# Down projections of a two-layer decoder step: a 2x2 block product of seven multiplications on part of six of the eight output rows

### Which function is being tuned?

```python
D_FF = ((8 * D_MODEL // 3 + 127) // 128) * 128
...
def swiglu(x, w_gu, w_down):
    gate, up = jnp.split(x @ w_gu, 2, axis=-1)
    return (jax.nn.silu(gate) * up) @ w_down
...
    for l in range(DEPTH):
        n = norm_g[l]
        x = x + 0.5 * rmsnorm(swiglu(rmsnorm(x, n[0]), w1_gu[l], w1_down[l]), n[1])
        m, S_a, S_r = mixer(rmsnorm(x, n[2]), pos, w_in[l], w_a2[l], b_a[l], gn_gla[l], gn_ret[l], w_out[l],
                            s_gla[l], s_ret[l])
        x = x + rmsnorm(m, n[3])
        x = x + 0.5 * rmsnorm(swiglu(rmsnorm(x, n[4]), w2_gu[l], w2_down[l]), n[5])
```

### What does the change do?

For output rows 0 to 5 (three pairs of rows) the first six tiles of h (three pairs) form 2x2 blocks: two rows, two tiles of h, two halves of 272 tokens. Each pair of rows takes these by seven block products (`down_terms`), 63 matmuls in place of 72. The other 16 tiles of a row are taken as before, now in four units of 4 tiles and token halves of 272, and begin with tile 6. Rows 6 and 7 are unchanged. VectorE forms sums of blocks of h (`input_blocks`), their low parts (`input_low`), sums of blocks of the weights (`down_sums`) and the low parts of the seven weight terms; ScalarE makes the high parts of both. VectorE adds the products to the rows' banks. The blocks of `w_down` come in transfers of their own, issued ahead of the fetches of h.

```diff
+    KPAIRS, ROW_PAIRS = 3, 3
+    BK = 2 * KPAIRS
+    BLOCK_KT = [(KF - BK) // UNITS] * UNITS
+    BLOCK_ROWS = 2 * ROW_PAIRS
+    DOWN_ORDER, DOWN_HIGHS = (0, 2, 3, 1, 5, 4, 6), (0, 1, 3, 2, 4, 5, 6)
+    DOWN_BANK, DOWN_SUM_BANK = {0: 4, 2: 5, 4: 6, 3: 7}, {1: 4, 2: 5, 3: 6, 4: 7}
+    BLOCK_BEHIND = (UNITS, 2, 2)
...
-                    k0 = sum(DOWN_KT[:u])
-                    sp.dma_start(raw[:, u, 0:DOWN_KT[u], :],
-                                 w_down[l, k0 * P:(k0 + DOWN_KT[u]) * P, 0:P].rearrange("(k p) m -> p k m", p=P))\
+                    k0 = BK + sum(BLOCK_KT[:u])
+                    sp.dma_start(raw[:, u, 0:BLOCK_KT[u], :],
+                                 w_down[l, k0 * P:(k0 + BLOCK_KT[u]) * P, 0:P].rearrange("(k p) m -> p k m", p=P))\
                         .then_inc(raw_ready[u], 16)
...
+            def down_blocks(l, f, r, w_down):
+
+                if r:
+                    sp.wait_ge(down_low.sem, down_low.at(l, down_at(f, r - 1, 6, DOWN_HIGHS)))
+                for kp in range(KPAIRS):
+                    rows = w_down[l, 2 * kp * P:(2 * kp + 2) * P, 2 * r * P:(2 * r + 2) * P]
+                    sp.dma_start(raw[:, kp, BLOCK_KT[kp]:BLOCK_KT[kp] + 4, :].rearrange("p (k r) m -> p k (r m)", k=2),
+                                 rows.rearrange("(k p) m -> p k m", p=P)).then_inc(down_loaded[kp], 16)
...
+                down_blocks(l, f, 0, w_down)
                 for part in range(3):
                     fetch(l, f, part)
...
+                for m in range(1, BLOCK_ROWS):
+                    for u in range(UNITS):
+                        k0 = BK + sum(BLOCK_KT[:u])
+                        unit(l * GROUPS + DOWN[f] + m, u, w_down[l, k0 * P:(k0 + BLOCK_KT[u]) * P, m * P:(m + 1) * P],
+                             BLOCK_KT[u])
+                    if m % 2 == 0:
+                        down_blocks(l, f, m // 2, w_down)
...
-                down_tile(0, 0, before_k=wait_h)
-                down_tile(1, 1)
-                with pe.Fori(1, DOWN_GROUPS // 2 - 1) as i:
-                    for par in range(2):
-
-                        pe.wait_ge(y_read.sem, l * y_read.per + i * 2 + (Y_AT[2 * f] + par - 1))
-                        down_tile(i * 2 + par, par)
+                for r in range(ROW_PAIRS):
+                    for e in range(2):
+                        m = 2 * r + e
+                        if r:
+                            wait(pe, y_read, l, Y_AT[2 * f] + m - 2)
+                        for u in range(UNITS):
+                            if e and u == BLOCK_BEHIND[r]:
+                                down_terms(l, f, r)
+                            row_unit(l, f, m, u, wait_h if m == 0 else None)
+                    if BLOCK_BEHIND[r] == UNITS:
+                        down_terms(l, f, r)
                 wait(pe, y_read, l, Y_AT[2 * f] + KD - 4)
                 down_tile(KD - 2, 0)
                 wait(pe, y_read, l, Y_AT[2 * f] + KD - 3)
                 last_down_tile(l, f)
...
+            def row_unit(l, f, m, u, before_k=None):
+
+                g, p = l * GROUPS + DOWN[f] + m, m % 2
+                for half, h0, n in half_units(BLOCK_KT[u]):
+                    s = split_slot(u, half)
+                    wait_split(g, u, half)
+                    for k in range(h0, h0 + n):
+                        kx = BK + sum(BLOCK_KT[:u]) + k
+                        if before_k:
+                            before_k(kx)
+                        first, last = kx == BK, kx == KF - 1
+                        for i, (w, v, kv) in enumerate(((w_hi, h_hi, kx), (w_hi, h_lo, (kx + LATE) % KF), (w_lo, h_hi, kx))):
+                            for a in range(2):
+                                ends = last and i == 2 and p == 1 and (a == 1 or BLOCK_BEHIND[m // 2] < UNITS)
+                                mm = pe.matmul(row_half(p, a), w[:, s, k - h0, :], v[:, kv, HALVES[a]],
+                                               start=(first and i == 0), stop=ends)
+                    mm.then_inc(split_used[s], 1)
+
+            def down_terms(l, f, r):
+
+                if r == 0:
+                    pe.wait_ge(dt_low.sem, dt_low.at(l, f * KPAIRS + KPAIRS - 1))
+                pe.wait_ge(down_low.sem, down_low.at(l, down_at(f, r, 5, DOWN_HIGHS)))
+                for j in DOWN_ORDER:
+                    if j == 6:
+                        pe.wait_ge(down_low.sem, down_low.at(l, down_at(f, r, 6, DOWN_HIGHS)))
+                    own = j in DOWN_BANK
+                    out = ps[:, DOWN_BANK[j], 0:TH] if own else {1: row_half(0, 0), 5: row_half(0, 1), 6: row_half(1, 0)}[j]
+                    ends = own or j != 6 or BLOCK_BEHIND[r] == UNITS
+                    for kp in range(KPAIRS):
+                        for i, (w, part) in enumerate(((down_hi, 0), (down_hi, 1), (down_lo, 0))):
+                            mm = pe.matmul(out, w[j][:, kp, :], down_input(j, kp, part),
+                                           start=(own and kp == 0 and i == 0), stop=(ends and kp == KPAIRS - 1 and i == 2))
+                    mm.then_inc(down_done.sem, 1)
...
+            def down_term_high(l, f, r, j):
+
+                if j in (0, 1, 6):
+                    for kp in range(KPAIRS):
+                        act.wait_ge(down_loaded[kp], 16 * ((2 * l + f) * ROW_PAIRS + r + 1))
+                else:
+                    act.wait_ge(down_sum.sem, down_sum.at(l, (f * ROW_PAIRS + r) * 4 + (2 if j == 4 else 3)))
+                if j == 6:
+                    act.wait_ge(down_done.sem, down_done.at(l, down_at(f, r, 0, DOWN_ORDER)))
+                act.activation(down_hi[j], down_source(j), ACT.Copy).then_inc(down_high.sem, 1)
+
+            def down_keep(l, f, r):
+
+                act.wait_ge(down_done.sem, down_done.at(l, down_at(f, r, 0, DOWN_ORDER)))
+                act.activation(tmp[:, 0, 0:TH], ps[:, DOWN_BANK[0], 0:TH], ACT.Copy).then_inc(down_kept.sem, 1)
+
+            def row_evict(l, q, m):
+
+                act.wait_ge(row_added.sem, row_added.at(l, q // 2 * BLOCK_ROWS + m))
+                evict(l, q, m)
+
+            def block_rows(l, q, g0):
+
+                f = q // 2
+                for kp in range(KPAIRS):
+                    act.wait_ge(dt_step.sem, dt_step.at(l, (f * KPAIRS + kp) * 5 + 4))
+                    act.activation(dt_part(kp, 0), dt_source(kp), ACT.Copy).then_inc(dt_high.sem, 1)
+                for r in range(ROW_PAIRS):
+                    if r:
+                        for u in (2, 3):
+                            split_high(g0 + 2 * r, u, BLOCK_KT)
+                    for j in DOWN_HIGHS[0:NTERM - 1]:
+                        down_term_high(l, f, r, j)
+                    for u in range(UNITS):
+                        split_high(g0 + 2 * r + 1, u, BLOCK_KT)
+                    if r == 0:
+                        for u in (0, 1):
+                            split_high(g0 + 2, u, BLOCK_KT)
+                    down_keep(l, f, r)
+                    down_term_high(l, f, r, 6)
+                    row_evict(l, q, 2 * r)
+                    if r == 1:
+                        for u in (0, 1):
+                            split_high(g0 + 4, u, BLOCK_KT)
+                    if r + 1 < ROW_PAIRS:
+                        row_evict(l, q, 2 * r + 1)
...
+                if q != 1:
+                    block_rows(l, q, g0)
...
+            def input_blocks(l, f, kp):
+
+                at, x4 = (f * KPAIRS + kp) * 5, dt_source(kp)
+                k = 2 * kp
+                wait(dve, h_ready, l, f * KF + KF - 1)
+                dve.tensor_tensor(x4.rearrange("p (k h) t -> p k h t", k=2),
+                                  h_hi[:, k:k + 2, :].bitcast(F32).rearrange("p k (h t) -> p k h t", h=2),
+                                  h_lo[:, k + LATE:k + LATE + 2, :].bitcast(F32).rearrange("p k (h t) -> p k h t", h=2),
+                                  ALU.add).then_inc(dt_step.sem, 1)
+                dve.wait_ge(dt_step.sem, dt_step.at(l, at))
+                dve.tensor_tensor(x4[:, 0, :], x4[:, 1, :], x4[:, 0, :], ALU.subtract).then_inc(dt_step.sem, 1)
+                dve.wait_ge(dt_step.sem, dt_step.at(l, at + 1))
+                dve.tensor_tensor(x4[:, 1, :], x4[:, 3, :], x4[:, 1, :], ALU.subtract).then_inc(dt_step.sem, 1)
+                dve.wait_ge(dt_step.sem, dt_step.at(l, at + 2))
+                dve.tensor_tensor(x4[:, 3, :], x4[:, 3, :], x4[:, 0, :], ALU.subtract).then_inc(dt_step.sem, 1)
+                dve.wait_ge(dt_step.sem, dt_step.at(l, at + 3))
+                dve.tensor_tensor(x4[:, 2, :], x4[:, 2, :], x4[:, 3, :], ALU.subtract).then_inc(dt_step.sem, 1)
+
+            def input_low(l, f, kp):
+
+                dve.wait_ge(dt_high.sem, dt_high.at(l, f * KPAIRS + kp))
+                dve.tensor_tensor(dt_part(kp, 1), dt_source(kp), dt_part(kp, 0).bitcast(F32), ALU.subtract)\
+                   .then_inc(dt_low.sem, 1)
+
+            def down_sums(l, f, r):
+
+                at = (f * ROW_PAIRS + r) * 4
```

(152 more changed lines are left out.)

### Where does the old version spend its time?

How to read it: one execution, slowest core, us unless ns; L and a number is a source line. 1 busy time by engine, 2 the same in 40 slices (tenths; PEclk the granted TensorE clock), 3 DMA queues, 4 the chain that set the end, 5 groups by cost and what they waited for, 6 DMA issues and landing times.

```text
span 2136.9 us, 43020 instructions
## 1 busy us (share of the span) xinstructions
PE 2104.0 (98%) x17095; PEld 2077.9 (97%) x17095; DVE 1294.9 (61%) x1995; ACT 958.8 (45%) x1743; POOL 860.3 (40%) x708
## 2 busy tenths in 40 slices
PE   8999999999999999999999999999999999999998
PEld 8999999999989999999999999999999899999998
DVE  5888700587368888840188884007863788888202
ACT  5455433442354555443355554234424554554333
POOL 3433444443315433344543334453432345333442
PEclk9999999999999999999999999999999999999999
DMA  5334443322234234442422345332322343344422
GB/s 153 89 105 126 161 129 88 90 80 75 65 97 138 78 88 118 127 159 85 117 70 81 113 130 166 118 109 61 81 68 60 97 139 89 90 120 123 158 87 76
DMA packets 389341, 224.54 MB, mean 105 GB/s; under 512 B 9780, under 2 KB 380264, under 8 KB 387880
## 3 DMA queue, kind: packets, MB, share of 16 engines
q1 hardware_dynamic: 372208, 213.19, 34.1%
q10 hardware_dynamic: 16952, 8.81, 1.5%
HBM read 200.41 MB, written 21.56 MB: 104 GB/s over the span
## 4 chain that ended last, share of the span: by engine, by line
PE 94%; DVE 4%; ACT 1%; issue 1%; DMA 0%; SPq 0%; DVEq 0%; ACTq 0%
PE ps L729 56%; PE ps L790 32%; PE ps L965 1%; DVE x L2044 1%; DVE y L2038 1%; DVE xs_lo L1778 1%; PE ps L1127 0%; PE ps L1144 0%; PE ps L1039 0%; ACT o_hi L1657 0%; DMA x_tok<-in_x_prompt_dram 0%; PE ps L757 0%; ACT xs_hi L1306 0%; PE ps L1066 0%; PE ps L1006 0%
## 5 line engine op out<-in xcount | busy, mean ns | idle before, releaser
L650 POOL TENSOR_TENSOR w_lo<-raw,w_hi 128x384 fp32r<-128x384 f32 (+1 forms) x452 | 557.9, 1244 | 667.5 <-ACT w_hi L1333 667.4
L1333 ACT ACTIVATE w_hi<-raw 128x384 fp32r<-128x384 f32 (+1 forms) x452 | 248.2, 560 | 479.3 <-PE ps L729 476.1
L790 PE MATMUL ps<-xb,w_hi 128*128 128x272 f32 x1872 | 356.0, 288 | 0.0
L729 PE MATMUL ps<-xs_hi,w_hi 128*128 128x288 f32 (+1 forms) x1568 | 344.7, 291 | 5.2 <-DVE xs_lo L1778 4.2
L729 PE MATMUL ps<-xs_hi,w_lo 128*128 128x288 f32 (+1 forms) x1568 | 340.6, 288 | 0.0
L729 PE MATMUL ps<-xs_lo,w_hi 128*128 128x288 f32 (+1 forms) x1568 | 339.7, 288 | 0.0
L790 PEld LDWEIGHTS ps<-xb,w_hi 128*128 128x128 f32 x1872 | 294.4, 188 | 0.9 <-DVE late_lo L1884 0.8
L790 PE MATMUL ps<-xb,w_lo 128*128 128x272 f32 x944 | 272.3, 288 | 0.0
L729 PEld LDWEIGHTS ps<-xs_hi,w_hi 128*128 128x128 f32 x1568 | 257.3, 189 | 12.1 <-DVE xs_lo L1778 6.2
L729 PE MATMUL ps<-h_hi,w_lo 128*128 128x256 f32 x1272 | 267.2, 289 | 0.0
L729 PE MATMUL ps<-h_lo,w_hi 128*128 128x256 f32 x1272 | 266.1, 288 | 0.0
(11 more groups left out here) (281 smaller groups left out, 3931.9 us busy)
## 6 DMA issues: line engine op xcount, KB each, us to landing
raw<-in_w_gu_dram SPq DMA_DIRECT2D x176, 512.0 KB, 4.1
raw<-in_w_in_dram SPq DMA_DIRECT2D x56, 512.0 KB, 3.8
raw<-in_w_down_dram SPq DMA_DIRECT2D x64, 384.0 KB, 3.4
raw<-in_w_down_dram SPq DMA_DIRECT2D x64, 320.0 KB, 3.1
h_away<-low_away SPq DMA_DIRECT2D x44, 272.0 KB, 4.5
h_lo<-h_away SPq DMA_DIRECT2D x8, 1088.0 KB, 7.5
raw<-in_w_out_dram SPq DMA_DIRECT2D x16, 512.0 KB, 4.0
ret_state<-in_state_ret_dram SPq DMA_DIRECT2D x8, 512.0 KB, 6.8
```

What stands on the lines that cost most here:

```text
L650: pool.tensor_tensor(lo, raw[:, u, k0:k0 + n, :], hi.bitcast(F32), ALU.subtract)\
L729: mm = pe.matmul(bank_part(bank, a), w, v[:, k, TOK[a]], start=(start and n == 0), stop=(stop and n == 2))
L790: mm = pe.matmul(ps[:, j, 0:TH], w[j][:, k, :], xb_part(c_, part, n)[:, k, :], start=(k == 0 and m == 0), stop=(k == KH - 1 and m == 2))
L1333: act.activation(hi, raw[:, u, k0:k0 + n, :], ACT.Copy).then_inc(hi_split, 1)
```

### What were the times without the change?

| | before |
|---|---|
| median of three executions | 2139.43 us (2138.98 to 2139.67) |
| profiled execution | 2138.64 us, span 2136.9 us |
| PE busy (matmul) | 2104.0 us, 98% of the span, 17095 matmuls |
| DVE / ACT / POOL busy | 1294.9 / 958.8 / 860.3 us |
| chain that ended last, by engine | PE 94%, DVE 4%, ACT 1%, issue 1% |
| granted TensorE clock, mean | 0.999 |

### What happened to the run time?

New time over old: 1.0191, so slower.

The changed kernel takes 2180.02 us (median of four, 2179.69 to 2180.72) against 2139.3 us before: a ratio of 1.0191, 95% interval 1.0173 to 1.0208, 40.7 us or 1.9% slower.

What follows compares the result with a forecast made beforehand. TensorE was taken to set the pace in a down stage, but to starve at its start: 2139.4 - 13.5 for matmuls saved + 40 for four waits = 2166 us, slower by 1.2%, likely range 2150 to 2178.

Steps and rivals of the forecast that it cites:

- The saving: In the four down stages, 108 fewer matmuls at 0.125 us: 13.5 us less, all on the path if TensorE stays fed.
- The wait for row 1's weights: Between rows 0 and 1 of each down stage: TensorE resumes near 283, 10 us late; four waits cost 40 us.
- The chain over VectorE: At each down stage's start: VectorE's input blocks, low parts, a wait and weight sums take about 17 us, from 263.6 to 280.
- a lower clock after the idle stretch: TensorE's clock after a wait: named with small waits at row 2 for the range's high end, 2178 us, without its own size.
- a later landing of the fetched h hides inside this wait: Row 0 of a down stage: fetched h, needed after 4 tiles, lands later within the 10 us wait before row 1; no added cost.
- The other side: VectorE's chain and high parts overlap, row 1 starts within 2 us of row 0's end: 2134 us; faster by over 0.2%, chance 0.07.
- the 8 us: Taken off the 13.5 us saving in the 2134 us case, where row 1 starts within 2 us of row 0's end.

### Why was the prediction wrong?

**The cause.** The change saves 108 matmuls and starves TensorE twice at the start of each of the four down stages. 41.4 us of waits come from order: 29.8 us because the split of row 1's weights stands in ScalarE's list behind the high parts of the input and weight blocks, which hang on VectorE, and 11.6 us because 768 KB of block transfers are issued ahead of the fetches of h while row 0 now needs the first of these after 4 tiles in place of 10 (3.4 us of the 11.6 stayed with the fetches issued first). About 15 us more by the starts in the trace are TensorE running at half clock behind those waits; filling the waits with matmuls took 11.5 us off the kernel, with a fill some 2 us too long. With the splits alone put ahead, the kernel took 2146.4 us in place of 2180.0; with the fetches alone put ahead, 2169.4; with both, 2133.9, below the kernel before.

**The saving, right as far as shown.** 27 matmuls a stage at 0.125 us, 13.5 us in all, was forecast. The count came down by 108, and with most waits gone the kernel was 4.9 us faster with 6.6 us of waits left. No run reached the 13.5 itself.

**The wait for row 1's weights, right in mechanism and place, too small in size.** Forecast: row 0 runs through, row 1 starts near 283, 10 us late in each stage, 40 us. Measured from row 0's start to row 1's, less the 11.95 us of 96 matmuls: 12.1, 10.9, 11.4 and 13.1 us, 47.5 in all. The wait between the rows alone was 29.8; the rest is the wait for the fetched h inside row 0 (11.6) and the slow matmuls behind it. So waits of 41.4 us against 40 agree only in their sum: row 0 did not run through. The chain over VectorE ended at 281.6, where 280 was forecast. (The terms forecast for that chain add up to 16.2 us, which fits the 280, and not to the 17 named there.)

**The step that failed: the clock had no term in the sum.** The prediction named "a lower clock after the idle stretch" for the high end of the range only, and gave it no price. In the trace of before, TensorE had run without a gap at a granted clock of 1.00 in the stage that the sum was built on, and its longest wait behind the start of the program, 2.44 us, ended at 640.60 with 1.00 in the 4 us behind it. So no such row priced an idle stretch of 10 us. Four of them were being forecast, and the term was put at nothing. Behind the waits of 7.4 us the clock was granted at 0.50, and 96 matmuls took 13.7 to 15.0 us in place of 11.95, 9.4 us in all; behind the shorter waits 5.4 us more. 2166 plus 14.8, and plus the 1.4 by which the waits exceed 40, is 2182; measured was 2180.0, and the 2 us between are open. With the idle time filled by matmuls whose product is thrown away, and nothing else changed, the clock stayed at 1.00 in the first stage's stretches, row 1 took 11.97 us, and the kernel took 2168.5 us, close to the 2166 forecast. The page "TensorE: Matmul & The Clock Gate" of the Trainium skill, in Part 1, has TensorE's clock gated to half, 1.2 GHz, when the engine has been idle and given back by sustained work; by that rule, the trace agrees for the long waits: 0.50 behind them, and 1.00 again further on in row 1 (290.5 to 298.5).

**A second step that was wrong: "a later landing of the fetched h hides inside this wait".** It does not. TensorE's stop in row 0 held up ScalarE's last split of row 0, the table load behind it, the first high part of the input blocks (272.90 us in place of 269.62 with the fetches first) and so VectorE, which idled for 3.04 us where about 1 was forecast. With the fetches issued first VectorE did not idle there, row 1 began 2.7 us sooner in the first stage, and the kernel was 10.7 us faster. I took row 1's start as fixed by a chain from the last of h, and left out that one link of it, the split of row 0, follows TensorE.

**The other side.** 2134 us was named for the case that row 1 starts within 2 us of row 0. The change as made is far from it, but with the two orders put right row 1 began within 1 us of row 0's end in each stage and the kernel measured 2133.9 us. That it agrees to the microsecond is luck: the 8 us were set aside for row 1's start, and what was missing from the 13.5 was mostly waits for the fetched h (4.8 us) and a row 1 that took 12.8 us in place of 11.95.

### What carries over to other kernels?

When new work is put on helper engines, check what already stands behind it in each engine's own list: here two reorderings of unchanged work moved the kernel by 46 us, from 1.9% slower to 0.2% faster, and the saving itself was 13.5. When a forecast has TensorE idle for several microseconds, add the clock behind the idle stretch to the sum: here 1.7 to 3.0 us behind each wait of 7.4 us. A transfer that an engine will need sooner than before goes ahead in its queue, and its delay must be followed through every engine that waits on the stalled one.

### What did the runs show of the hardware?

The clock does not follow the length of a short wait alone. In the changed kernel waits of 1.99, 2.70 and 3.80 us for the fetched h were followed by about 1.6 to 1.8 us of loss at the lower clock, one of 3.06 us by 0.25 us; all four waits of about 7.4 us were followed by it. The granted clock in the 3 us behind the waits of 3.06 and 1.99 us, and, with row 1's splits put ahead, behind one of 2.31 us and soon after one of 2.44 us:

```profile
953.30:956.30 3.00, 3.00 (x24) 3.00 (x25) 2.90 (x5) 0.42 (x1) 0.70 (x1) 1.00 0.99 402
1340.50:1343.50 3.00, 3.00 (x18) 3.00 (x17) 2.90 (x5) 0.42 (x1) 0.99 (x1) 0.61 0.98 405
```

```profile
266.30:269.30 3.00, 3.00 (x25) 3.00 (x25) 2.90 (x5) 0.42 (x1) 0.74 (x1) 1.00 0.99 416
1322.80:1325.80 3.00, 3.00 (x15) 3.00 (x15) 2.90 (x5) 0.42 (x1) 0.75 (x1) 0.50 1.00 384
```

VectorE and GpSimd slowed each other. With row 1's splits moved ahead, GpSimd's low parts fell among VectorE's input blocks. VectorE in that run, and GpSimd:

```profile
269.79 0.44 DVE L2211 TENSOR_TENSOR y<-y 128x272 f32<-128x272 f32 x1
...
275.10 0.85 DVE L2209 TENSOR_TENSOR y<-y 128x272 f32<-128x272 f32 x1
```

```profile
273.93 4.42 POOL L737 TENSOR_TENSOR w_lo<-raw,w_hi 128x256 fp32r<-128x256 f32 x4 [3.10 <-ACT w_hi L1460]
```

The same subtraction of 272 columns takes 0.44 us alone and 0.85 while GpSimd works, and GpSimd's four low parts take 4.42 us, 1.1 us each, where one took 0.74 in the kernel before. The Trainium skill's page "SBUF — State Buffer", in "SBUF: two separate sides", has the two engines take turns at a shared pair of ports, each for a whole instruction, where VectorE reads two inputs from SBUF and GpSimd reads it too; by that rule, the trace agrees, as both slowed in the same stretch.
